# Neighbourhood attention in a hybrid encoder layer: values as the stationary operand, output transposed, two heads side by side

## The chip, the cores and the metric

The kernel runs on one core of one Trainium2 chip. The metric is the device time of one execution in microseconds (us), the median of several runs. The engines are TensorE (PE in the profile, PEld its weight loads), VectorE (DVE), ScalarE (ACT), GpSimd (POOL) and SyncE (SP, which here only starts DMA transfers). They run their own programs and wait for each other through semaphores.

## The reference, cut to what matters

One encoder layer on 1024 tokens of width 1024 in f32. The tokens are a grid of 16 rows by 64 columns. After an RMS norm and a combined projection, 4 heads do differential attention and 8 heads of width 64 do neighbourhood attention:

```python
# per grid row r: the 8 key rows rs..rs+7 around it, and of these 16 columns around each query
s = jnp.einsum('bhcd,bhicjd->bhcij', q_r, k_win).astype(jnp.float32) * scale
s = s + bias.transpose(0, 2, 1, 3)[None]
p = jax.nn.softmax(s.reshape(B, NA_HEADS, GRID_W, kr * NA_COLS), axis=-1)
...
return jnp.einsum('bhcij,bhicjd->bhcd', p.astype(v_win.dtype), v_win)
...
x = x + jnp.concatenate([o_diff, o_na], axis=-1) @ w_out[l]
```

After that come a cross attention into 256 memory tokens, a top-4-of-32 mixture of experts and a last norm. The change touches the neighbourhood attention and the projection by `w_out` behind it.

## The kernel before, in words

The order of work is: norm and transposed activations `hT` (features on partitions); differential attention, one trip of a loop per head; neighbourhood attention, one trip per pair of heads (4 trips, `NA_PAIRS`); the projection by `w_out` over 8 tiles of 128 tokens (the mix); memory attention; routing; the experts. Each engine has a program of its own, written out by hand, and each runs in its own order; every count of a semaphore is written out too.

One trip of the neighbourhood loop projects K and Q of the pair (L693), V (L701, its first half before and its second half after the first two score steps), splits Q and K into high and low parts, and then works through 16 steps u: token tile t = u // 2 and head c2 = u % 2. A tile of 128 queries (two grid rows) sees a window of 512 or 576 keys (`na_window`): tiles 0, 1, 6 and 7 have 512 (4 chunks of 128), tiles 2 to 5 have 576 (5 chunks, the last half empty). Per step:

- TensorE, `scores(u)` (L765, through L707 and L709): two score matmuls of 512 keys, or four of 288, into bank 0-1 or 2-3.
- VectorE, `add_bias(u)` (L1416, instruction L1424): adds the bias table, writes `sp[:, u % 4]` and takes the row's maximum; `negate_max` (L1430).
- ScalarE: Exp in place in `sp` with the row's sum (L1179); then `copy_turned(u - 1)` (L1174).
- TensorE, `turn(u)` (L776, L784): transposes the weights chunk by chunk into banks 4-5. There is one place for it, so turn(u) waits for the copy of u - 1.
- ScalarE, `copy_turned(u)`: the transposed weights into `pT2[:, u % 2]`.
- TensorE, `weigh(u)` (L787, L794): per chunk one matmul with the weights of 128 keys by 128 queries stationary and V (64 columns) moving, into bank 6 or 7.
- VectorE: `invert_sum` (L1434, 1/sum) and `normalise` (L1439: the bank times 1/sum per partition, into `mix[:, t]`, tokens on partitions).

TensorE's order is turn(u), scores(u + 2), weigh(u - 1). VectorE's is add_bias(u), invert_sum(u - 3), negate_max(u), normalise(u - 3). ScalarE's is Exp(u), copy_turned(u - 1). An f32 matmul of this kernel is two records in the profile; a transpose is one.

In the mix VectorE scales the four differential heads of a tile (`mix_scale`, L1458), TensorE transposes all eight 128-wide blocks of the tile into banks 0-1 (`mix_turn`, L811, L816), VectorE copies them to `hT` times a gain (`mix_copy`, L1461, L1463), and TensorE multiplies by `w_out` (L834, 16 matmuls of 512 columns). mix_turn(t + 1) runs ahead of the matmuls of t and waits for mix_copy(t).

On SyncE's queue the load of the last three blocks of `w_out` waits for the last scores (L391), and three loads for the memory attention wait for the last weigh (L393 to L396).

Of the kernel before, what the change touches and what calls it, by code (L numbers as in the profile page):

```python
# [19 lines left out]
ALU = mybir.AluOpType  # L20
# [3 lines left out]
P = 128  # L24
D = 1024
S = 1024
KD = D // P
# [97 lines left out]

NA_EDGE = 14 * GRID_W
# [3 lines left out]
def encoder_layer(nc, x, mem, norm_mix_g, w_in, lambda_q1, lambda_k1, lambda_q2, lambda_k2, subln_g, rpb,  # L130
# [3 lines left out]
    with ctx:  # L134
# [29 lines left out]
        mixg = sb("mixg", [P, KD])  # L164
# [19 lines left out]

        r0, r1, r2 = (arena[:, i * 8192:(i + 1) * 8192] for i in range(3))
# [12 lines left out]
        mix = r2.rearrange("p (t n) -> p t n", t=NT)  # L198
# [6 lines left out]
        acomb = xn[:, 2, :]  # L205
        v_sb = c(S, "p (t n) -> p t n", t=NT)
# [6 lines left out]
        junk = c(P)  # L213
        sub_ms = c(DIFF_HEADS * NT)
# [76 lines left out]
        setup = stage_sems(sem, "setup", "vec_cleared vec_in lam_in mem_in wmkv_in rpb_zero rpb_in bias_made small_in "  # L291
                 "vecT_made vecT_copied mkv_made mkv_copied alibi_made lam_dots lam_exp ident_made pads_zero kz_zero")
        norms = [stage_sems(sem, f"norm{i}", "squared rinv scaled turned copied") for i in range(3)]
        na = stage_sems(sem, "na", "w_in tab_in proj proj_copied split scores biased exp turned turned_copied out out_copied")
# [24 lines left out]
        def _(sp_):  # L319
# [73 lines left out]
            sp_.wait_ge(na["out"], 16 * NA_PAIRS)  # L393
# [88 lines left out]
        def _(pool):  # L482
# [11 lines left out]
            for a, vector in enumerate((lambda_q1, lambda_k1, lambda_q2, lambda_k2)):  # L494
                pool.dma_start(lamv[:, a, :], vector[0:1, :].to_broadcast([P, HD])).then_inc(setup["lam_in"], 16)
# [32 lines left out]
            pool.wait_ge(diff["comb"], NT * DIFF_HEADS)  # L528
            pool.memset(sp[:, :, 576:640], 0.0).then_inc(setup["pads_zero"], 1)
# [117 lines left out]
        def _(pe):  # L647
# [112 lines left out]
            with pe.Fori(0, NA_PAIRS) as i:  # L760
                project_keys(i, na)
                project_values(0, na)
                pe.wait_ge(na["split"], i * SPLITS + SPLITS)

                def scores(u):  # L765
                    t, c2 = divmod(u, 2)
                    first, width, _ = na_window(t)
                    b = 2 * (u % 2)
                    if u >= 2:
                        pe.wait_ge(na["biased"], i * 16 + u - 1)  # L770
                    at, w = na_place(width)
                    for a in range(0, width, w):
                        last = score(bank(b, 2)[:, at + a:at + a + w], c2, t, first + a, w)
                    last.then_inc(na["scores"], 1)

                def turn(u):  # L776
                    chunks = -(-na_window(u // 2)[1] // P)
                    if u == 0:
                        pe.wait_ge(na["proj_copied"], i * COPIES + COPIES)
                    pe.wait_ge(na["exp"], i * 16 + u + 1)  # L780
                    if u >= 1:
                        pe.wait_ge(na["turned_copied"], i * 16 + u)
                    for a in range(chunks):
                        last = pe.transpose(bank(4, 2)[:, a * P:(a + 1) * P], sp[:, u % 4, a * P:(a + 1) * P], ident[:, :])  # L784
                    last.then_inc(na["turned"], 1)

                def weigh(u):  # L787
                    t, c2 = divmod(u, 2)
                    first, width, _ = na_window(t)
                    chunks = -(-width // P)  # L790
                    pe.wait_ge(na["turned_copied"], i * 16 + u + 1)
                    pe.wait_ge(na["out_copied"], i * 16 + u - 1 + BANKS)
                    for a in range(chunks):
                        last = pe.matmul(bank(6 + u % 2)[:, 0:HD], pT2[:, u % 2, a * P:(a + 1) * P],  # L794
                                         v_sb[:, first // P + a, c2 * HD:(c2 + 1) * HD], start=(a == 0), stop=(a == chunks - 1))
                    last.then_inc(na["out"], 1)

                scores(0)
                scores(1)
                project_values(1, na)  # L800
                for u in range(16):
                    turn(u)
                    if u + 2 < 16:
                        scores(u + 2)
                    if u >= 1:
                        weigh(u - 1)
                weigh(15)
            pe.wait_ge(na["out_copied"], NA_PAIRS * 16 + BANKS)


            def mix_turn(t):  # L811
                pe.wait_ge(mixed["scaled"], t + 1)
                if t >= 1:
                    pe.wait_ge(mixed["copied"], t)
                for k in range(KD):
                    last = pe.transpose(bank(0, 2)[:, k * P:(k + 1) * P], mix[:, t, k * P:(k + 1) * P], ident[:, :])  # L816
                last.then_inc(mixed["turned"], 1)
# [8 lines left out]
            for t in range(NT):  # L826
                if t + 1 < NT:
                    mix_turn(t + 1)
                pe.wait_ge(mixed["copied"], t + 1)
                if t >= 2:  # L830
                    pe.wait_ge(mixed["added"], t - 1)
                for n in range(2):
                    for k in range(KD):
                        last = pe.matmul(bank(4 + 2 * (t % 2) + n), hT[:, k, t * P:(t + 1) * P],  # L834
                                         wout[k][:, n * HALF:(n + 1) * HALF], start=(k == 0), stop=(k == KD - 1))
                last.then_inc(mixed["made"], 1)
                if t >= 1:
                    norm1_turn(t - 1)
# [225 lines left out]
        def _(act):  # L1064
# [210 lines left out]
        def vector_program(dve):  # L1275
# [18 lines left out]
            dve.memset(mixg[:, :], 1.0)  # L1294
            link(dve.memset(lam[:, 4:6], 0.0))
            link(dve.tensor_scalar(mixg[:, 0:DIFF_HEADS], vecT[:, G_SUB:G_SUB + 1].to_broadcast([P, DIFF_HEADS]),
                                   1.0 - LAM_INIT, None, ALU.mult))

            dve.wait_ge(setup["lam_in"], 64)
# [102 lines left out]
            dve.wait_ge(setup["small_in"], 32)  # L1402
            dve.wait_ge(setup["pads_zero"], 1)
            rows_all = 2 * NA_TABLE // GRID_W
            with dve.Fori(0, NA_PAIRS) as i:
                link.enter(i, 1 + 4 + 16 + 16)
# [49 lines left out]
            def mix_scale(t):  # L1456
                v = mix[:, t, 0:DIFF_HEADS * P].rearrange("p (h v) -> p h v", h=DIFF_HEADS)
                dve.tensor_tensor(v, v, sub_rs.rearrange("p (h t o) -> p h t o", h=DIFF_HEADS, o=1)[:, :, t, :]  # L1458
                                  .to_broadcast([P, DIFF_HEADS, P]), ALU.mult).then_inc(mixed["scaled"], 1)

            def mix_copy(t):  # L1461
                dve.wait_ge(mixed["turned"], t + 1)
                dve.tensor_tensor(hT_tile(t), bank(0, 2).rearrange("p (k n) -> p k n", k=KD),  # L1463
                                  mixg[:, :].rearrange("p (k o) -> p k o", o=1).to_broadcast([P, KD, P]),
# [232 lines left out]
```

## Time and profile before

| | |
|---|---|
| Time, median of 3 runs | 2688.22 us (2687.23 to 2689.35) |
| The profiled execution's own time | 2690.88 us |
| Its span, first to last instruction | 2689.1 us |
| TensorE busy | 2555.5 us, 95% of the span |
| VectorE busy | 922.9 us, 34% |
| ScalarE busy | 583.6 us, 22% |
| GpSimd busy | 357.6 us, 13% |
| Mean granted TensorE clock | 0.979 of full speed |
| Neighbourhood attention, 4 trips | 388.0 to 692.1 us |
| The mix, up to the next stage's first matmul | 692.1 to 819.75 us |

A busy time counts overlapping instructions of one engine once. The span lies 1.8 us below the execution's own time, and the execution 2.7 us above the median; parts of it are read as parts of 2690.88 us, and a difference of two kernels is carried over to the median.

### The profile page before, as it was taken

The page shows a single profiled execution, that of the slowest core. Times are in us where ns is not written, and L with a number is a line of the kernel's source. Part 1 is how long each engine was busy: PE and PEld are TensorE (multiplying, and loading weights), DVE is VectorE, ACT ScalarE, POOL GpSimd, SP SyncE. Part 2 cuts the span into 40 slices and gives each one's busy share as a digit, 9 for nine tenths or more (in the row PEclk, how much of TensorE's full clock was granted, in tenths as well). Part 3 has the DMA queues.
Part 4 walks back from the last instruction along what each step waited for, and adds up shares of the span by engine and source line. Part 5 has one row for each costly group of instructions (what it writes and reads, how often), then busy time and mean ns, then how long its engine had stood idle before and what let it go on. Part 6 is the DMA issues. An engine that isn't in the chain of part 4 may idle for free.

```text
span 2689.1 us, 42117 instructions
## 1 busy us (share of the span) xinstructions
PE 2555.5 (95%) x15033; PEld 1983.8 (74%) x15034; DVE 922.9 (34%) x2223; ACT 583.6 (22%) x1099; POOL 357.6 (13%) x526
## 2 busy tenths in 40 slices
PE   7999999999998949999999999999999999999994
PEld 4766677777654748878877787868887887788782
DVE  3553554444321522332322333323223332323332
ACT  4543453433212400110110011111101110011111
POOL 3000000000000240211211121212111111111122
PEclk9999999999999959999999999999999999999997
DMA  5101121010101253996976899979677986877974
GB/s 187 43 18 41 41 58 47 25 45 22 57 0 63 110 181 125 335 320 224 328 246 231 282 331 322 319 274 307 237 258 255 314 309 230 284 255 272 322 261 146
DMA packets 254606, 519.36 MB, mean 193 GB/s; under 512 B 40945, under 2 KB 67281, under 8 KB 254561
## 3 DMA queue, kind: packets, MB, share of 16 engines
q1 hardware_dynamic: 236416, 476.42, 49.8%
q0 software_dynamic: 18144, 42.36, 6.9%
q8 instruction: 26, 0.43, 0.1%
q14 instruction: 20, 0.16, 0.0%
HBM read 489.17 MB, written 44.78 MB: 199 GB/s over the span
## 4 chain that ended last, share of the span: by engine, by line
PE 82%; SPq 10%; issue 4%; DMA 2%; ACT 1%; DVE 1%; POOL 1%; DVEq 0%; POOLq 0%; ACTq 0%
PE PS L986 39%; PE PS L996 16%; SPq L356 9%; PE PS L834 4%; PE PS L693 4%; PE PS L1005 4%; PE PS L970 2%; PE PS L701 2%; PE PS L794 2%; PE PS L784 1%; PE PS L849 1%; PE PS L894 1%; PE PS L652 1%; PE PS L919 1%; PE PS L709 1%
## 5 line engine op out<-in xcount | busy, mean ns | idle before, releaser
L986 PE MATMUL PS<-hT,arena 128*128 128x128 f32 (+2 forms) x8192 | 1051.9, 291 | 14.2 <-issue 14.2
L986 PEld LDWEIGHTS PS<-hT,arena 128*128 128x128 f32 x8192 | 1046.7, 191 | 24.9 <-issue 24.9
L996 PE MATMUL PS<-arena,work 128*128 128x512 f32 x1024 | 450.0, 592 | 0.0
L1236 ACT ACTIVATE hT<-hT 128x192 f32<-128x192 f32 x256 | 92.9, 363 | 1462.3 <-DVE hT L1591 1462.3
L1589 DVE TENSOR_SCALAR hT<-PS,b1T 128x192 f32<-128x192 f32 x256 | 107.0, 418 | 711.9 <-PE PS L986 711.9
L996 PEld LDWEIGHTS PS<-arena,work 128*128 128x128 f32 x1024 | 190.1, 190 | 214.3 <-issue 214.3
L693 PE MATMUL PS<-hT,arena 128*128 128x512 f32 x512 | 221.6, 593 | 5.5 <-DMA arena<-in_w_in 3.7
L693 PEld LDWEIGHTS PS<-hT,arena 128*128 128x128 f32 x512 | 96.6, 190 | 124.9 <-issue 120.6
L578 POOL DMA_INDIRECT total<-hT x32 | 52.0, 1625 | 969.6 <-DVE hT L1611 969.6
L1603 DVE SCALAR_TENSOR_TENSOR hT<-PS,hT 128x512 f32<-128x512 f32 x64 | 48.1, 751 | 344.2 <-PE PS L996 344.2
L701 PEld LDWEIGHTS PS<-arena,hT 128*128 128x128 f32 x1024 | 116.8, 192 | 4.5 <-issue 3.8
L701 PE MATMUL PS<-arena,hT 128*128 128x128 f32 x1024 | 116.9, 275 | 0.0
L1591 DVE TENSOR_SCALAR hT<-PS,b1T 128x192 f32<-128x192 f32 x256 | 104.6, 408 | 0.0
L1005 PE MATMUL PS<-arena,work 128*64 128x512 f32 x448 | 99.2, 595 | 0.0
L970 PEld LDWEIGHTS PS<-ident,work 128*128 128x128 f32 x528 | 62.9, 143 | 48.0 <-issue 47.7
L1353 DVE CUSTOM_DVE_ANT_0 work<-PS,work 128x1024 f32<-128x1024 f32 x64 | 78.4, 1225 | 56.4 <-PE PS L709 50.9
L707 PE MATMUL PS<-k_high,q_parts 128*128 128x512 f32 (+1 forms) x224 | 89.4, 403 | 8.5 <-DVE st L1359 8.5
L1582 DVE SCALAR_TENSOR_TENSOR work<-hT 128x192 f32<-128x192 f32 x256 | 91.8, 359 | 8.8
L1581 DVE TENSOR_TENSOR hT<-hT 128x192 f32<-128x192 f32 x256 | 89.5, 349 | 0.0
L502 POOL TENSOR_SCALAR st<-st 128x1 f32<-128x1 f32 x34 | 14.5, 427 | 551.4 <-ACT work L1071 517.8
L834 PE MATMUL PS<-arena,hT 128*128 128x512 f32 x192 | 85.0, 592 | 0.0
L970 PE MATMUL PS<-ident,work 128*128 128x128 f32 x528 | 69.8, 276 | 13.6 <-DMA work<-h_rows,hT 13.6
(184 smaller groups left out, 2327.3 us busy)
## 6 DMA issues: line engine op xcount, KB each, us to landing
arena<-in_w SPq DMA_DIRECT2D x128, 2048.0 KB, 12.6
arena<-in_w SPq DMA_DIRECT2D x32, 4096.0 KB, 17.7
work<-in_b SPq DMA_DIRECT2D x32, 512.0 KB, 18.4
arena<-in_w_in SPq DMA_DIRECT2D x24, 512.0 KB, 5.2
work<-na_bias SPq DMA_DIRECT2D x4, 1472.0 KB, 6.1
total<-xres SPq DMA_DIRECT2D x9, 512.0 KB, 3.6
xres<-in_x SPq DMA_DIRECT2D x8, 512.0 KB, 11.8
h_rows<-work SPq DMA_DIRECT2D x8, 512.0 KB, 2.8
```

Of the source, the lines that this page charges most:

```text
L356: sp_.dma_start(na_bias[:, bass.ds(q + half * HD, 1), first:first + n * GRID_W] .rearrange("h a (r c) -> h (a r) c", r=n), src).then_inc(s ...
L693: last = pe.matmul(bank(2 * j + n), wqkv[:, j, k, :], hT[:, k, n * HALF:(n + 1) * HALF], start=(k == 0), stop=(k == KD - 1))
L701: last = pe.matmul(bank(4 + n)[:, t * P:(t + 1) * P], hT[:, k, (4 * n + t) * P:(4 * n + t + 1) * P], wqkv[:, 2, k, :], start=(k == 0), sto ...
L834: last = pe.matmul(bank(4 + 2 * (t % 2) + n), hT[:, k, t * P:(t + 1) * P], wout[k][:, n * HALF:(n + 1) * HALF], start=(k == 0), stop=(k == ...
L970: last = pe.transpose(b[:, (2 * kk + a) * P:(2 * kk + a + 1) * P], xg[:, a, k * P:(k + 1) * P], ident[:, :])
L986: last = pe.matmul(bank(m % 2)[:, g * CAP:g * CAP + cols], buf[:, k, g, (m % 4) * P:(m % 4 + 1) * P], xT[:, k, 0:cols], start=(k == 0), st ...
L996: last = pe.matmul(bank(2 + h), actT[:, k, 0:P], wD[:, k, h * HALF:(h + 1) * HALF], start=(k == 0), stop=(k == KF - 1))
L1005: last = pe.matmul(bank(6)[h * CAP2:(h + 1) * CAP2, :], actT[:, k, P:CAP], wD[:, k, h * HALF:(h + 1) * HALF], start=(k == 0), stop=(k == K ...
L1236: act.activation(ep[:, m % 2, 2, :], ep[:, m % 2, 0, :], ACT.Sigmoid, scale=ALPHA).then_inc(ns["sig"], 1)
L1582: dve.scalar_tensor_tensor(out=actT[:, m, :], in0=ep[:, m % 2, 1, :], scalar=1.0 - LIMIT, in1=ep[:, m % 2, 3, :], op0=ALU.max, op1=ALU.mul ...
L1589: dve.tensor_scalar(ep[:, m % 2, 1, :], bank(m % 2)[:, CAP:2 * CAP], b1T[:, bass.ds(e * 16 + 8 + m, 1)], 1.0 + LIMIT, ALU.add, ALU.min)
L1591: dve.tensor_scalar(ep[:, m % 2, 0, :], bank(m % 2)[:, 0:CAP], b1T[:, bass.ds(e * 16 + m, 1)], LIMIT, ALU.add, ALU.min).then_inc(ns["gated ...
```

## The change

The weights are no longer stationary. `weigh(t)` does both heads of a tile: per chunk and head, V (128 keys by 64 columns) is stationary and the transposed weights (128 queries) move, and the output is the transposed one, head 0 on partitions 0 to 63 and head 1 on 64 to 127 of bank 7. As queries now lie along the free axis, 1/sum can't be a per-partition factor any more: VectorE makes `inverse` = identity times 1/sum (128 x 128), a matmul with a stationary matrix of ones (128 x 64) spreads it over the partitions into the second part of bank 7, and VectorE copies that to SBUF and multiplies the output by it, into `mixT`, which is in the form that the projection wants. So the mix transposes and copies four blocks per tile and not eight. The transposed weights now have two places in banks 4 to 6 (`na_turned`) and four in SBUF (`pT4`); the output has one bank where it had two.

TensorE's order is now turn(u), scores(u + 2), and for even u from 2 on weigh(u // 2 - 1); after turn(15) comes weigh(7).

```diff
+NA_CHUNKS = -(-(NA_ROWS + 1) * GRID_W // P)
+        def na_turned(u, at, n):
+            first = at if u % 2 == 0 else 2 * HALF - P + at
+            return bank(4, 3)[:, first:first + n]
...
-        mix = r2.rearrange("p (t n) -> p t n", t=NT)
+        mix = r2[:, 0:4096].rearrange("p (t n) -> p t n", t=NT)
+        mixT = r2[:, 4096:8192].rearrange("p (k n) -> p k n", k=NA_PAIRS)
+        c4 = carver(xn.rearrange("p a n -> p (a n)"), 3 * D)
+        pT4 = c4(4 * NA_CHUNKS * P, "p (a n) -> p a n", a=4)
+        inverse = c4(4 * P, "p (a n) -> p a n", a=4)
+        ones_na = junk[:, 0:HD]
...
-            sp_.wait_ge(na["out"], 16 * NA_PAIRS)
+            sp_.wait_ge(na["out"], NT * NA_PAIRS)
...
-                pool.dma_start(lamv[:, a, :], ...).then_inc(setup["lam_in"], 16)
+                pool.dma_start(lamv[:, a, :], ...).then_inc(setup["small_in"], 16)
...
             pool.wait_ge(diff["comb"], NT * DIFF_HEADS)
+            link(pool.memset(ones_na, 1.0))
             pool.memset(sp[:, :, 576:640], 0.0).then_inc(setup["pads_zero"], 1)
...
@@ TensorE, in turn(u) @@
-                    if u >= 1:
-                        pe.wait_ge(na["turned_copied"], i * 16 + u)
-                    for a in range(chunks):
-                        last = pe.transpose(bank(4, 2)[:, a * P:(a + 1) * P], sp[:, u % 4, a * P:(a + 1) * P], ident[:, :])
+                    order = list(range(chunks)) if u % 2 == 0 else [*range(1, chunks), 0]
+                    if u >= 2:
+                        pe.wait_ge(na["turned_copied"], i * 16 + u - 1)
+                    for a in order:
+                        if a == order[-1] and u >= 1 and (u % 2 or chunks == NA_CHUNKS):
+                            pe.wait_ge(na["turned_copied"], i * 16 + u)
+                        last = pe.transpose(na_turned(u, a * P, P), sp[:, u % 4, a * P:(a + 1) * P], ident[:, :])
...
@@ TensorE @@
-                def weigh(u):
-                    t, c2 = divmod(u, 2)
+                def weigh(t):
                     first, width, _ = na_window(t)
                     chunks = -(-width // P)
-                    pe.wait_ge(na["turned_copied"], i * 16 + u + 1)
-                    pe.wait_ge(na["out_copied"], i * 16 + u - 1 + BANKS)
+                    pe.wait_ge(na["turned_copied"], i * 16 + 2 * t + 2)
+                    pe.wait_ge(na["out_copied"], i * NT + t + BANKS)
                     for a in range(chunks):
-                        last = pe.matmul(bank(6 + u % 2)[:, 0:HD], pT2[:, u % 2, a * P:(a + 1) * P],
-                                         v_sb[:, first // P + a, c2 * HD:(c2 + 1) * HD], start=(a == 0), stop=(a == chunks - 1))
+                        for c2 in range(2):
+                            pe.matmul(bank(7)[c2 * HD:(c2 + 1) * HD, 0:P], v_sb[:, first // P + a, c2 * HD:(c2 + 1) * HD],
+                                      pT4[:, (2 * t + c2) % 4, a * P:(a + 1) * P], start=(a == 0), stop=(a == chunks - 1))
+                    pe.wait_ge(na["inverted"], i * 16 + 2 * t + 2)
+                    for c2 in range(2):
+                        last = pe.matmul(bank(7)[c2 * HD:(c2 + 1) * HD, P:2 * P], ones_na, inverse[:, (2 * t + c2) % 4, :],
+                                         start=True, stop=True)
                     last.then_inc(na["out"], 1)
...
-                    if u >= 1:
-                        weigh(u - 1)
-                weigh(15)
+                    if u >= 2 and u % 2 == 0:
+                        weigh(u // 2 - 1)
+                weigh(NT - 1)
...
@@ TensorE, in mix_turn(t) @@
-                if t >= 1:
-                    pe.wait_ge(mixed["copied"], t)
-                for k in range(KD):
-                    last = pe.transpose(bank(0, 2)[:, k * P:(k + 1) * P], mix[:, t, k * P:(k + 1) * P], ident[:, :])
+                if t >= 2:
+                    pe.wait_ge(mixed["copied"], t - 1)
+                for k in range(DIFF_HEADS):
+                    last = pe.transpose(bank(t % 2)[:, k * P:(k + 1) * P], mix[:, t, k * P:(k + 1) * P], ident[:, :])
...
@@ TensorE, in the projection: the stationary operand @@
-hT[:, k, t * P:(t + 1) * P]
+(hT[:, k, :] if k < DIFF_HEADS else mixT[:, k - DIFF_HEADS, :])[:, t * P:(t + 1) * P]
...
@@ ScalarE @@
-                    if u >= 2:
-                        act.wait_ge(na["out"], i * 16 + u - 1)
+                    if u >= 4:
+                        act.wait_ge(na["out"], i * NT + u // 2 - 1)
-                    act.activation(pT2[:, u % 2, 0:w], bank(4, 2)[:, 0:w], ACT.Copy).then_inc(na["turned_copied"], 1)
+                    act.activation(pT4[:, u % 4, 0:w], na_turned(u, 0, w), ACT.Copy).then_inc(na["turned_copied"], 1)
...
@@ VectorE, setup @@
-            dve.memset(mixg[:, :], 1.0)
-            dve.wait_ge(setup["lam_in"], 64)
+            dve.wait_ge(setup["small_in"], 96)
...
@@ VectorE @@
                 def invert_sum(u):
-                    dve.wait_ge(na["out"], i * 16 + u + 1)
+                    dve.wait_ge(na["exp"], i * 16 + u + 1)
                     return link.mark(dve.reciprocal(rinv[:, u % 4:u % 4 + 1], rsum[:, u % 4:u % 4 + 1]))
-                def normalise(u, inverted):
-                    t, c2 = divmod(u, 2)
+                def spread_inverse(u, inverted):
                     link.need(inverted)
-                    dve.tensor_scalar(mix[:, t, bass.ds(HALF + c2 * HD + i * P, HD)], bank(6 + u % 2)[:, 0:HD],
-                                      rinv[:, u % 4:u % 4 + 1], None, ALU.mult).then_inc(na["out_copied"], 1)
+                    if u >= 4:
+                        dve.wait_ge(na["out"], i * NT + u // 2 - 1)
+                    dve.tensor_scalar(inverse[:, u % 4, :], ident[:, :], rinv[:, u % 4:u % 4 + 1], None,
+                                      ALU.mult).then_inc(na["inverted"], 1)
+                def normalise(t):
+                    dve.wait_ge(na["out"], i * NT + t + 1)
+                    turned = mixT[:, bass.ds(i, 1), t * P:(t + 1) * P].rearrange("p a n -> p (a n)")
+                    link(dve.tensor_copy(turned, bank(7)[:, P:2 * P]))
+                    dve.tensor_tensor(turned, bank(7)[:, 0:P], turned, ALU.mult).then_inc(na["out_copied"], 1)
                 for u in range(16):
                     biased = add_bias(u)
-                    if u >= 3:
-                        inverted = invert_sum(u - 3)
+                    if u >= 2:
+                        inverted = invert_sum(u - 2)
                     negate_max(u, biased)
-                    if u >= 3:
-                        normalise(u - 3, inverted)
-                for u in range(13, 16):
-                    normalise(u, invert_sum(u))
+                    if u >= 2:
+                        spread_inverse(u - 2, inverted)
+                    if u >= 5 and u % 2:
+                        normalise((u - 5) // 2)
+                for u in (14, 15):
+                    spread_inverse(u, invert_sum(u))
+                normalise(NT - 2)
+                normalise(NT - 1)
...
@@ VectorE, in mix_copy(t): four blocks from bank(t % 2) @@
-                dve.tensor_tensor(hT_tile(t), bank(0, 2).rearrange("p (k n) -> p k n", k=KD),
+                dve.tensor_tensor(hT_tile(t)[:, 0:DIFF_HEADS, :], bank(t % 2).rearrange("p (k n) -> p k n", k=DIFF_HEADS),
```

The first wait on `out_copied` in a kernel run is fed by a count of 2 (`BANKS`) that VectorE adds at the start, so weigh(t) of a trip passes its wait once normalise(t - 1) of the same trip is done.

## Rows read from the trace of the kernel before

**Rows 1.** The page: the chain that ended last, share of the span by line
```profile
PE PS L986 39%; PE PS L996 16%; SPq L356 9%; PE PS L834 4%; PE PS L693 4%; PE PS L1005 4%; PE PS L970 2%; PE PS L701 2%; PE PS L794 2%; PE PS L784 1%; PE PS L849 1%; PE PS L894 1%; PE PS L652 1%; PE PS L919 1%; PE PS L709 1%
```

**Rows 2.** Chain that ended last, whole span, one pair: start us, us, what
```profile
499.80 7.16 PE PS L701 x64
...
540.17 27.52 PE PS L693 x64
```

**Rows 3.** The same chain from 500 to 540 us, the second pair
```profile
511.38 0.63 PE PS L784 x4
...
516.48 0.84 PE PS L794 x8
...
519.46 0.55 PE PS L784 x5
520.01 0.13 PE PS L707
...
520.55 1.06 PE PS L794 x10
...
532.66 0.23 PE PS L707
```

**Rows 4.** VectorE in order of time, one head of the second pair
```profile
516.66 0.76 DVE L1424 CUSTOM_DVE_ANT_0 work<-PS,work 128x576 f32<-128x576 f32 x1 [0.83 <-PE PS L709]
...
517.35 0.16 DVE L1434 RECIPROCAL st<-st 128x1 f32<-128x1 f32 x1
517.47 0.15 DVE L1430 TENSOR_SCALAR st<-st 128x1 f32<-128x1 f32 x1
```

**Rows 5.** VectorE groups by line and shape
```profile
L1517 DVE TENSOR_TENSOR arena<-arena 128x128 f32<-128x128 f32 x8 | 2.3, 293 | 0.3
...
L1293 DVE TENSOR_SCALAR b1T<-b1T 128x256 f32<-128x256 f32 x1 | 0.3, 295 | 0.0
L1288 DVE COPY vecT<-PS 128x128 f32<-128x128 f32 x1 | 0.3, 291 | 15.8 <-PE PS L659 15.8
```

**Rows 6.** ScalarE group, by line and shape
```profile
L1174 ACT ACTIVATE arena<-PS 128x512 f32<-128x512 f32 x32 | 18.7, 583 | 4.0 <-PE PS L784 3.5
```

**Rows 7.** The chain from 1059 to 1150 us, in the experts
```profile
1059.63 6.87 PE PS L996 x16
...
1067.38 7.02 PE PS L1005 x32
1074.39 28.78 PE PS L986 x256
...
1118.66 28.59 PE PS L986 x256
```

**Rows 8.** TensorE's weight loads there, in order of time
```profile
1067.31 0.20 PEld L1005 LDWEIGHTS PS<-arena,work 128*64 128x64 f32 x4 [0.17 <-DVE hT L1603]
```

**Rows 9.** The chain from 684 to 714 us, end of attention and projection
```profile
690.25 1.87 PE PS L794 x16
...
692.65 0.70 DVE arena L1458
...
694.59 1.24 DVE hT L1463
695.82 0.14 issue
...
697.90 14.35 PE PS L834 x32
712.25 0.87 PE PS L816 x8
```

**Rows 10.** Busy time from 695 to 699.2 us: PE, PEld, DVE, ACT, POOL; PEclk; DMA
```profile
695.00:699.20 4.20, 3.24 (x10) 2.43 (x11) 2.63 (x3) 0.00 (x0) 0.00 (x0) 0.59 1.04 394
```

**Rows 11.** VectorE in order of time, start of the first pair
```profile
394.65 3.22 DVE L1409 TENSOR_TENSOR work<-work 128x2944 f32<-128x2944 f32 x1 [6.63 <-POOL work L529]
```

**Rows 12.** All engines in order of time, start of the kernel
```profile
5.97 0.57 POOL L497 DMA_DIRECT2D work<-in_col_mask  x1
```

More of the change, by code:

```diff
@@ L163, in encoder_layer @@
         vecT = sb("vecT", [P, P])
-        mixg = sb("mixg", [P, KD])
+        mixg = sb("mixg", [P, DIFF_HEADS])
         b1T = sb("b1T", [P, 4 * P])
@@ L290, in encoder_layer @@
         tile_in = [sem(f"tile_in{t}") for t in range(NT)]
-        setup = stage_sems(sem, "setup", "vec_cleared vec_in lam_in mem_in wmkv_in rpb_zero rpb_in bias_made small_in "
+        setup = stage_sems(sem, "setup", "vec_cleared vec_in mem_in wmkv_in rpb_zero rpb_in bias_made small_in "
                  "vecT_made vecT_copied mkv_made mkv_copied alibi_made lam_dots lam_exp ident_made pads_zero kz_zero")
         norms = [stage_sems(sem, f"norm{i}", "squared rinv scaled turned copied") for i in range(3)]
-        na = stage_sems(sem, "na", "w_in tab_in proj proj_copied split scores biased exp turned turned_copied out out_copied")
+        na = stage_sems(sem, "na", "w_in tab_in proj proj_copied split scores biased exp inverted turned turned_copied out out_copied")
         diff = stage_sems(sem, "diff", "w_in proj proj_copied split scores biased exp comb turned turned_copied out out_copied squared meansq")
@@ L494, in _ @@
             for a, vector in enumerate((lambda_q1, lambda_k1, lambda_q2, lambda_k2)):
-                pool.dma_start(lamv[:, a, :], vector[0:1, :].to_broadcast([P, HD])).then_inc(setup["lam_in"], 16)
+                pool.dma_start(lamv[:, a, :], vector[0:1, :].to_broadcast([P, HD])).then_inc(setup["small_in"], 16)
             pool.dma_start(brt[:, :], b_router[0:1, :].to_broadcast([P, E])).then_inc(setup["small_in"], 16)
@@ L804, in _ @@
                         scores(u + 2)
-                    if u >= 1:
-                        weigh(u - 1)
-                weigh(15)
-            pe.wait_ge(na["out_copied"], NA_PAIRS * 16 + BANKS)
+                    if u >= 2 and u % 2 == 0:
+                        weigh(u // 2 - 1)
+                weigh(NT - 1)
+            pe.wait_ge(na["out_copied"], NA_PAIRS * NT + BANKS)
             def mix_turn(t):
                 pe.wait_ge(mixed["scaled"], t + 1)
-                if t >= 1:
-                    pe.wait_ge(mixed["copied"], t)
-                for k in range(KD):
-                    last = pe.transpose(bank(0, 2)[:, k * P:(k + 1) * P], mix[:, t, k * P:(k + 1) * P], ident[:, :])
+                if t >= 2:
+                    pe.wait_ge(mixed["copied"], t - 1)
+                for k in range(DIFF_HEADS):
+                    last = pe.transpose(bank(t % 2)[:, k * P:(k + 1) * P], mix[:, t, k * P:(k + 1) * P], ident[:, :])
                 last.then_inc(mixed["turned"], 1)
@@ L833, in _ @@
                     for k in range(KD):
-                        last = pe.matmul(bank(4 + 2 * (t % 2) + n), hT[:, k, t * P:(t + 1) * P],
+                        last = pe.matmul(bank(4 + 2 * (t % 2) + n),
+                                         (hT[:, k, :] if k < DIFF_HEADS else mixT[:, k - DIFF_HEADS, :])[:, t * P:(t + 1) * P],
                                          wout[k][:, n * HALF:(n + 1) * HALF], start=(k == 0), stop=(k == KD - 1))
@@ L1293, in vector_program @@
             link(dve.tensor_scalar(b1e[:, :, 1, :], b1e[:, :, 1, :], 1.0, None, ALU.add))
-            dve.memset(mixg[:, :], 1.0)
             link(dve.memset(lam[:, 4:6], 0.0))
-            link(dve.tensor_scalar(mixg[:, 0:DIFF_HEADS], vecT[:, G_SUB:G_SUB + 1].to_broadcast([P, DIFF_HEADS]),
+            link(dve.tensor_scalar(mixg[:, :], vecT[:, G_SUB:G_SUB + 1].to_broadcast([P, DIFF_HEADS]),
                                    1.0 - LAM_INIT, None, ALU.mult))
-            dve.wait_ge(setup["lam_in"], 64)
+            dve.wait_ge(setup["small_in"], 96)
             for a in range(2):
@@ L1401, in vector_program @@
             dve.sem_inc(na["out_copied"], BANKS)
-            dve.wait_ge(setup["small_in"], 32)
+            dve.wait_ge(setup["small_in"], 96)
             dve.wait_ge(setup["pads_zero"], 1)
@@ L1405, in vector_program @@
             with dve.Fori(0, NA_PAIRS) as i:
-                link.enter(i, 1 + 4 + 16 + 16)
+                link.enter(i, 1 + 4 + 16 + 16 + NT)
                 dve.wait_ge(na["tab_in"], i * 16 + 16)
@@ L1456, in mix_scale @@
             def mix_scale(t):
-                v = mix[:, t, 0:DIFF_HEADS * P].rearrange("p (h v) -> p h v", h=DIFF_HEADS)
+                v = mix[:, t, :].rearrange("p (h v) -> p h v", h=DIFF_HEADS)
                 dve.tensor_tensor(v, v, sub_rs.rearrange("p (h t o) -> p h t o", h=DIFF_HEADS, o=1)[:, :, t, :]
@@ L1462, in mix_copy @@
                 dve.wait_ge(mixed["turned"], t + 1)
-                dve.tensor_tensor(hT_tile(t), bank(0, 2).rearrange("p (k n) -> p k n", k=KD),
-                                  mixg[:, :].rearrange("p (k o) -> p k o", o=1).to_broadcast([P, KD, P]),
+                dve.tensor_tensor(hT_tile(t)[:, 0:DIFF_HEADS, :], bank(t % 2).rearrange("p (k n) -> p k n", k=DIFF_HEADS),
+                                  mixg[:, :].rearrange("p (k o) -> p k o", o=1).to_broadcast([P, DIFF_HEADS, P]),
                                   ALU.mult).then_inc(mixed["copied"], 1)
```

## Prediction

> **What bounds the kernel now.** I read first which line carries the chain that ended last. It is TensorE nearly everywhere, and the experts (L986, L996) hold more than half of the span; the change touches L794 and L784, some 3% [rows 1]. So the whole of the answer lies in two places, the neighbourhood loop and the mix, and what they lose or gain moves the rest as a block. The four trips of the loop repeat: from the end of the second half of the V projection (499.80 + 7.16 = 506.96) to the next trip's first projection (540.17) are 33.21 us [rows 2]. Inside them TensorE runs almost without a gap: five transposes 0.55, the scores of 576 keys four times 0.13 = 0.53 (of 512 keys twice 0.23 = 0.47), ten weigh records 1.06, eight 0.84 [rows 3]. A tile of five chunks thus takes 2 x (0.55 + 0.53 + 1.06) = 4.28 us, all of it TensorE; four transposes are 0.44. VectorE and ScalarE keep up, with idle time in each step.
>
> **TensorE's own work.** A weigh record now has 128 moving columns and not 64. The V projection has such records, 64 in 7.16 us, 0.11 each [rows 2]; a record of 64 columns takes 0.106 now (1.06 / 10) [rows 3]. Run one after the other, the new ones would gain nothing. But the two heads write separate halves of the partitions with 64 stationary columns, and this kernel already does that at L1005: 32 records of 512 columns in 7.02 us, where L996 takes 6.87 for 16 of the same width [rows 7], and four weight loads of 64 columns are done in 0.20 us [rows 8]. So two heads cost the time of one, and a step of two records is 0.11: 0.88 or 1.10 us per tile, where there are 1.68 or 2.12 now. The spreading matmuls add two such steps, 0.22. Going to half-width work and back isn't free: L1005 takes 7.02 - 6.87 = 0.15 too much, and the group behind it 28.78 against 28.59, 0.19 [rows 7]. Out of a stall the 0.15 gives way to a start-up of 0.19 (four transposes after idle time 0.63 against 0.44 [rows 3]). A visit to weigh is then 0.15 + 0.88 + 0.22 + 0.19 = 1.44 us without a stall, 1.48 (four chunks) or 1.70 (five) behind one.
>
> The 0.34 per visit is the dearest term in it, 32 visits or 10.9 us. The Trainium skill (TensorEngine Tiling (Array Packing), Key Properties) has a rule for it: changing the tiling mode drains TensorE. By that rule both ends are paid, as in the rows; were neither, the sum would be lower by the 32 x 0.19 that I count at the far end.
>
> **The wait that is added.** Bank 7 is now the only output bank, and weigh(t) waits for normalise(t - 1), which clears it. VectorE reaches normalise(t - 1) only after add_bias(2t + 3), reciprocal, negate and spread_inverse(2t + 1), and add_bias(2t + 3) needs scores(2t + 3). TensorE has between scores(2t + 3) and weigh(t) only turn(2t + 2) and scores(2t + 4), 0.55 + 0.53 = 1.08 us of cover. VectorE's path: the bias starts at 516.66, 0.18 after the scores end at 516.48 [rows 3, 4]; from there to the negation's start 0.81 and its 0.15 [rows 4]; the identity times 1/sum (128 columns from SBUF) lies between the 0.15 of one column [rows 4] and the 0.295 of 256 [rows 5], I take 0.23; the copy out of the bank 0.29 and the multiplication 0.29, both as 128-column rows have them [rows 5]; and 0.14 until TensorE starts again [rows 9]. That is 0.18 + 0.96 + 0.23 + 0.58 + 0.14 = 2.09 us, less cover 1.08: TensorE stands for about 1.0 us, before start-up, at nearly every tile. Queued behind the waiting weigh are turn(2t + 3) and scores(2t + 5), so ScalarE's next copy and VectorE's next bias come late too, and the loop closes on itself: the stall can't be worked off.
>
> From one weigh's end to the next the time is a turn, a scores, 2.09 and a stalled visit. t = 1: 0.44 + 0.53 + 2.09 + 1.48 = 4.54. t = 2, 3, 4: 0.55 + 0.53 + 2.09 + 1.70 = 4.87 each. t = 5: 0.55 + 0.47 + 2.09 + 1.70 = 4.81. t = 6: 0.44 + 0.47 + 2.09 + 1.48 = 4.48. t = 7 has one turn ahead, whose copy it needs: 0.44 + 0.14 + 0.58 [rows 6] + 0.14 + 1.48 = 2.78; weigh(14) of the old order covered that copy. The start: turn(2) ends 5.05 us after 506.96 now [rows 3] and no longer waits for ScalarE's copy, of whose 0.58 some 0.45 goes; then 0.53 + 1.44, so 6.57. Sum 6.57 + 4.54 + 14.61 + 4.81 + 4.48 + 2.78 = 37.8 against 33.2: **4.6 us more per trip, 18.3 in four**. The freed ScalarE wait of one transposition place gives no more, as TensorE hardly waited there.
>
> **The mix.** From the last weigh (690.25 + 1.87 = 692.12) to the projection's first matmul (697.90) are 5.78 us [rows 9], a bare chain. New: copy and multiplication with their waits 0.7, scale 0.70, 0.14, four transposes 0.63, half of the eight-block copy (1.24, so some 0.69), 0.14 = 3.0; the second tile's transposes no longer wait for the first copy, and lie beside it. That is 2.8 less. The clock had fallen there (mean 0.59 [rows 10]), and the first 32 projection matmuls took 14.35 against 2 x 6.87 [rows 7, 9]; it may fall at another place, between 0.6 less and 1.1 more, I take 0.2 more. Six later tiles save four transposes each, half of 0.87 [rows 9]: 2.6. **The mix: 5.2 less.**
>
> **At nothing, with their cover.** GpSimd's memset of the ones delays VectorE's table addition of the first trip, already held by GpSimd [rows 11], by one short instruction, under the 27.52 us of the first projections [rows 2]; bare it would cost a few tenths. VectorE's first wait takes in two more small transfers, issued by 6.5 us [rows 12], before the transposed vectors that it waits for ahead of them; bare, 1 us. SyncE's load of the last `w_out` blocks still goes after scores(15), now further from the end; its three loads behind the last weigh are wanted over 100 us later. Fewer mix copies free VectorE beside a bound TensorE.
>
> **The sum.** 2690.88 + 18.3 - 5.2 = 2704.0 for the profiled execution, and with 13.1 on the median of 2688.22, **2701 us**, 0.5% slower. Bounds: far switch cost nothing, -6; the identity product at 0.15 or 0.295, and link waits between VectorE's instructions 0 to 0.15, times six stalls and four trips, -2 to +5; the clock in the mix -1 to +1. So 2692 to 2708 for this case alone.
>
> **The rivals.** *The wait is covered* (chance 0.09): VectorE gets to normalise(t - 1) while TensorE is still in its turn and scores, because some part of its path is shorter or TensorE later than I read. It decides at 2.09 against 1.08. Then t = 2 takes 2 x 0.55 + 2 x 0.53 + 1.66 = 3.82 and not 4.87; the six stalled tiles together give back 7.1 us a trip, a trip is 2.5 us shorter than before, and with the mix the kernel takes 2688 - 10 - 5 = 2673. For it: VectorE is busy only a third of the span. Against it: the bias and the negation alone take 0.96 + 0.18 of the 1.08. The Trainium skill (TensorEngine Tiling (Array Packing), When to Use Tiling) recommends this very swap where the moving side has 64 columns, at up to twice the speed; by that rule alone weigh would fall by some 23 us and the kernel to 2660. The same page (PSUM Bottleneck) warns that tiling doesn't speed up the emptying of PSUM, which is what my stall is.
>
> *The halves run one after the other* (0.08): different V and weights in each half could spoil what L1005 shows, where both halves share a stationary tile. Each visit then costs 9 + 2 steps of 0.11 more, 1.2 x 32 = 39: 2740. Against it: the loads there are separate instructions and also overlap [rows 8].
>
> *The clock falls in the stalls* (0.05): as after the gap at the mix [rows 10]. TensorE's 28 us a trip of this part at half clock in a third of the time would add 9 x 4 = 37: 2738. Against it: the longest stall is 1.7 us between 2.8 us of work.
>
> *It comes to nothing* (0.08): hand-overs cheaper than counted, both bounds at their low ends together; 2688 to 2693.
>
> **How the numbers follow.** Forecast 0.70, the four rivals 0.30. Two runs of this kernel can be told apart from about 0.2%, 5.4 us. Slower by more: 0.70 + 0.08 + 0.05 less the low end of the first, 0.80; within: 0.11; faster: 0.09. The range leaves out the covered wait below and the two dear rivals above, with a margin for small costs not seen: 2691 to 2714.
>
> **What would show it.** The trips' starts lie 80.6 us apart, where now four trips take 388.0 to 692.1, 76.0 each. TensorE waits for VectorE's multiplication out of bank 7 about 1 us in seven of eight visits; ten-record pairs of weigh take 1.1 us. VectorE's copy and multiplication take 0.29 each. The mix's first matmul comes 3 us after the last weigh, its tiles 0.44 apart less. I am wrong if TensorE doesn't wait for VectorE there, or if the two heads' records follow each other at 0.11.

## The result and the profile after

The changed kernel takes 2698.66 us (median of 7 runs, 2696.2 to 2700.64) where the kernel before takes 2688.27 in the same session: a ratio of 1.0038, interval 1.0028 to 1.0049, 10.4 us slower. The profiled execution is one of 2700.11 us with a span of 2698.3, 9.2 above the span of before. The page's engine row, against the busy times in the table of before:

```profile
PE 2540.1 (94%) x15129; PEld 1954.7 (72%) x15130; DVE 930.1 (34%) x2286; ACT 585.6 (22%) x1099; POOL 357.6 (13%) x527
```

TensorE is busy for 15 us less and the profiled execution is 9 us longer: the time is in waits. The chain that ended last shows where (start us, us, what), over the whole span:

```profile
387.39 27.73 PE PS L704 x64
...
467.29 27.66 PE PS L704 x64
...
547.11 27.66 PE PS L704 x64
...
626.94 27.66 PE PS L704 x64
...
710.15 14.75 PE PS L852 x32
725.35 13.73 PE PS L852 x32
740.39 13.73 PE PS L852 x32
...
829.79 13.74 PE PS L868 x32
```

The trips of the neighbourhood loop start 79.8 to 79.9 us apart (387.39, 467.29, 547.11, 626.94), where they were 76.0. The last weigh, with its spreading matmuls, ends at 706.79. So the loop takes 319.4 us against 304.1, **15.3 more**; from its end to the next stage's first matmul (829.79) are 123.0 against 127.6, **4.6 less**. The loop starts 0.6 earlier and the rest is 0.9 shorter than before. That isn't put down to the change: the first load of the chain took 9.25 us in this execution and 10.05 in that of before, and in the experiments below the start of the loop scatters by more than 2 us. 15.3 - 4.6 - 1.5 = 9.2.

One tile in the middle of the second trip, from the same chain asked from 505 to 550 us. In the middle of a trip all of before's lines were TensorE's [rows 3]; now the chain leaves TensorE at each tile:

```profile
525.71 0.70 PE PS L798 x5
...
526.81 0.14 PE PS L720
526.95 0.03 issue
...
527.13 0.14 DVE work L1442
...
527.90 0.07 DVE st L1452
527.98 0.01 DVE st L1448
...
528.11 0.07 DVE arena L1458
...
528.33 0.30 DVE arena L1464
...
528.65 0.30 DVE arena L1465
528.96 0.04 issue
529.00 1.31 PE PS L808 x20
530.31 0.22 PE PS L812 x4
530.53 0.70 PE PS L798 x5
```

The first line is where the tile before leaves its visit to weigh. Read from the second: the score matmuls end at 526.95 (this is scores(2t + 3)); VectorE's bias (L1442) starts at 527.13 and goes over into the reciprocal (L1452) and negation (L1448); the identity times 1/sum (L1458), the copy (L1464) and the multiplication (L1465) out of bank 7 follow, and 0.04 after the last of them TensorE starts the 20 weigh records, which take 1.31, and the 4 spreading records, 0.22. From 526.95 to 529.00 are 2.05 us. TensorE's own work in between isn't on the chain; how long it stood is in the groups by line and shape of one trip (504 to 545 us):

```profile
L808 PE MATMUL PS<-arena 128*64 128x128 f32 x128 | 8.5, 278 | 6.2 <-DVE arena L1465 6.2
...
L1458 DVE TENSOR_SCALAR arena<-ident,st 128x128 f32<-128x128 f32 x16 | 4.6, 286 | 0.3
...
L1464 DVE COPY arena<-PS 128x128 f32 x7 | 2.0, 291 | 0.7 <-PE PS L812 0.7
L1465 DVE TENSOR_TENSOR arena<-PS,arena 128x128 f32 x7 | 2.0, 291 | 0.2
```

The idle time in front of weigh is 6.2 us in a stretch with seven visits, all of it up to VectorE's multiplication L1465. The first of them, t = 0, has no wait; the other six stand for 0.88 to 1.55 us. So do all four trips, by the waits of TensorE's matmuls over the whole loop (us in total, times, longest):

```profile
PE PS L808 <- DVE arena L1465: 25.1, 24, 1.5
```

That is six visits of eight. In the eighth, t = 7, TensorE waits for ScalarE's copy of the last transposed weights (L1193), 3.3 us in four trips.

The end of the loop and the start of the mix, from the chain there; VectorE's copy and multiplication of the last tile and its scaling of the mix (L1487) stand between the last spreading matmuls and the first transposes of the mix (L834):

```profile
706.55 0.24 PE PS L812 x4
...
706.91 0.30 DVE arena L1464
...
707.45 0.69 DVE arena L1487
...
708.27 1.88 PE PS L834 x8
```

### The profile page after: what moved, and what is told of

It reads as the page before. It is cut to its first block, busy times and chain, and to the rows that moved or that the text cites. A ratio compares the mean times of both kernels' runs of the same rounds, so it can differ in the third digit from the quotient of the medians.

```text
span 2698.3 us, 42433 instructions
## 1 busy us (share of the span) xinstructions
PE 2540.1 (94%) x15129; PEld 1954.7 (72%) x15130; DVE 930.1 (34%) x2286; ACT 585.6 (22%) x1099; POOL 357.6 (13%) x527
## 4 chain that ended last, share of the span: by engine, by line
PE 80%; SPq 10%; issue 5%; DMA 2%; DVE 1%; ACT 1%; POOL 0%; DVEq 0%; POOLq 0%; ACTq 0%
PE PS L1005 39%; PE PS L1015 16%; SPq L366 9%; PE PS L852 4%; PE PS L704 4%; PE PS L1024 4%; PE PS L989 2%; PE PS L712 2%; PE PS L808 1%; PE PS L868 1%; PE PS L913 1%; PE PS L798 1%; PE PS L663 1%; PE PS L938 1%; PE PS L879 1%
## 5 line engine op out<-in xcount | busy, mean ns | idle before, releaser
L1005 PE MATMUL PS<-hT,arena 128*128 128x128 f32 (+2 forms) x8192 | 1051.5, 292 | 13.9 <-issue 13.9
L1005 PEld LDWEIGHTS PS<-hT,arena 128*128 128x128 f32 x8192 | 1046.3, 192 | 24.8 <-issue 24.8
L704 PE MATMUL PS<-hT,arena 128*128 128x512 f32 x512 | 221.7, 594 | 3.5 <-ACT vmem L1118 1.8
L704 PEld LDWEIGHTS PS<-hT,arena 128*128 128x128 f32 x512 | 96.8, 190 | 123.1 <-issue 121.0
L1024 PE MATMUL PS<-arena,work 128*64 128x512 f32 x448 | 99.2, 596 | 0.0
L720 PE MATMUL PS<-k_low,q_parts 128*128 128x512 f32 (+1 forms) x224 | 80.8, 365 | 0.0
```

The lines of the kernel that those rows point to most:

```text
L704: last = pe.matmul(bank(2 * j + n), wqkv[:, j, k, :], hT[:, k, n * HALF:(n + 1) * HALF], start=(k == 0), stop=(k == KD - 1))
L1005: last = pe.matmul(bank(m % 2)[:, g * CAP:g * CAP + cols], buf[:, k, g, (m % 4) * P:(m % 4 + 1) * P], xT[:, k, 0:cols], start=(k == 0), st ...
L1024: last = pe.matmul(bank(6)[h * CAP2:(h + 1) * CAP2, :], actT[:, k, P:CAP], wD[:, k, h * HALF:(h + 1) * HALF], start=(k == 0), stop=(k == K ...
```

## The experiments

Each kernel ran beside the kernel before on the same chip; the median of before was 2689.24 us beside e1 to e4 and 2690.21 beside e5 to e8. "A trip" is the distance between the starts of two trips in the chain of its profile: 76.0 before, 79.8 changed.

**e1_early: VectorE clears the bank one step earlier.**

```diff
-                    if u >= 5 and u % 2:
-                        normalise((u - 5) // 2)
+                    if u >= 4 and u % 2 == 0:
+                        normalise((u - 4) // 2)
```

> The changed kernel with one thing moved: VectorE does normalise(t - 1) at step 2t + 2, right after spread_inverse(2t), and not at step 2t + 3 behind the next bias. Theory (the single output bank is cleared late, because VectorE's order puts a bias, a negation and a spreading ahead of it): out of the second step's path, the 0.62 us of copy and multiplication fit beside turn and scores (1.08 us), TensorE's wait in front of weigh goes for t = 1 to 6, a trip falls from 36.9 to about 31 us, the kernel by about 24 us to 2675, below the kernel before. Rival 1 (the half-width visits themselves are dear, the wait only shows where they end): the trip stays near 37, less than 5 us gained. Rival 2 (a wait for ScalarE's copies takes its place): trips of about 34, the kernel about 2687.

Measured: 2673.73 us, ratio to before 0.9943 (0.9929 to 0.9957), 25 us below the changed kernel's 2698.66; a trip is 73.8, by the chain over the whole span of its profile:

```profile
386.06 27.73 PE PS L704 x64
...
459.96 27.66 PE PS L704 x64
...
533.77 27.66 PE PS L704 x64
```

Its chain in the second trip stays on TensorE:

```profile
516.60 0.70 PE PS L798 x5
...
519.00 1.24 PE PS L808 x20
520.25 0.22 PE PS L812 x4
520.47 0.70 PE PS L798 x5
```

and for the weigh matmuls and their weight loads together, over all trips, what they stood idle for (us in total, times):

```profile
  issue: 6.2, 28
  DVE arena L1465: 4.0, 4
  ACT arena L1193: 3.3, 4
```

From the transposes at 516.60, behind one weigh, to those at 520.47, behind the next, are 3.87 us, where the changed kernel needs 4.82 (525.71 to 530.53). The first two of the three idle lines are the weight loads'; of the matmuls' own 24 waits for L1465 none is left, and what is left to them are the four for ScalarE's copy at the end of a trip, the same 3.3 us as in the changed kernel. Both rivals fall: the half-width visits aren't where the loss lay, and ScalarE's copies put no wait of that size in its place. The two kernels do the same work, and by the profiles 24 of the 25 us are the loop's (four trips, 6.0 each); 1.2 are the mix's, where the clock stayed at full speed in e1's profile and fell in the changed kernel's. So the loss and some 14 us more hung on the place of two instructions.

**e2_two_copies: more on VectorE's path.**

```diff
                     link(dve.tensor_copy(turned, bank(7)[:, P:2 * P]))
+                    dve.tensor_copy(junk[:, HD:P], bank(7)[:, P:P + HD])
```

> The changed kernel with a second copy of 64 columns out of bank 7, for nothing, between VectorE's copy and its multiplication, some 0.22 us. Theory (these instructions lie on the loop's path at seven tiles of eight): 0.22 x 7 x 4 = 6 us more than the changed kernel, 2705. Rival (TensorE waits for something else that ends at the same time): no more than 1 us.

Measured: 2703.6 us, 4.9 more than the changed kernel in another session; a trip is 80.6, 0.8 more, 3.2 in four. The rival (no more than 1 us) falls. The copy takes 0.22 us, but part of it fills the gap in which the multiplication waited for the copy before it, as e2's VectorE work in order of time shows (start us, us, line):

```profile
525.55 0.29 DVE L1464 COPY arena<-PS 128x128 f32 x1
525.88 0.23 DVE L1465 COPY work<-PS 128x64 f32<-128x64 f32 x1
526.02 0.28 DVE L1466 TENSOR_TENSOR arena<-PS,arena 128x128 f32 x1
```

From the copy's start to the multiplication's are 0.47 us and not 0.32 (528.33 to 528.65 in the changed kernel), 0.15 more; 0.8 / 0.15 is between five and six tiles a trip, and six wait. The theory's place is right; its size was counted without the overlap, and at seven tiles.

**e3_no_inverse_copy: less on it.**

```diff
-                link.enter(i, 1 + 4 + 16 + 16 + NT)
+                link.enter(i, 1 + 4 + 16 + 16)
...
-                    link(dve.tensor_copy(turned, bank(7)[:, P:2 * P]))
-                    dve.tensor_tensor(turned, bank(7)[:, 0:P], turned, ALU.mult).then_inc(na["out_copied"], 1)
+                    dve.tensor_tensor(turned, bank(7)[:, 0:P], ident[:, :], ALU.mult).then_inc(na["out_copied"], 1)
```

> The changed kernel without VectorE's copy of the spread 1/sum out of bank 7; the multiplication takes the identity matrix in its place, so the output leaves out the softmax's division (TensorE still does the spreading matmuls). Theory: 0.32 us less on the loop's path, seven times in four trips, 9 us less than the changed kernel, 2690. Rival: no more than 1 us.

A trip is 77.9, 1.95 less, which is 0.32 at six tiles; four trips give 7.8 of the 9 expected, and the 24 waits of TensorE for VectorE's multiplication fall from 25.1 us to 17.3. The whole kernel took 2654.71, far less, but that isn't this wait: from the stage behind the mix (819.28) to the end its profile has 1833 us where the changed kernel has 1868.5. Other values reach the router, and the experts' work shrinks: by the groups from 1000 to 2600 us, L1024, the part for rows above 128, has 352 records against 416, which is 14 of the 35.5 us. The group of the changed kernel from 1000 to 2600 us, and below it the same of e3:

```profile
L1024 PE MATMUL PS<-arena,work 128*64 128x512 f32 x416 | 92.1, 596 | 0.0
```

In e3:

```profile
L1024 PE MATMUL PS<-arena,work 128*64 128x512 f32 x352 | 78.0, 595 | 0.0
```

Over the whole stretch behind the mix another 14 us are gone from L1005, where 512 records of 160 moving columns have become records of 128. So of kernels that change the values only the trips can be compared.

**e4_early_heads_apart and e8_one_half: what two halves at once are worth.** In e4:

```diff
-                    for a in range(chunks):
-                        for c2 in range(2):
+                    for c2 in range(2):
+                        for a in range(chunks):
```

and in e8 besides, both heads into the same half of the array:

```diff
-                            pe.matmul(bank(7)[c2 * HD:(c2 + 1) * HD, 0:P], ...
+                            pe.matmul(bank(7)[0:HD, 2 * c2 * P:(2 * c2 + 1) * P], ...
```

> The kernel of e1_early with the order of the weigh matmuls turned: all chunks of head 0, then all of head 1. Theory (two halves run at once only where their records stand next to each other): of 8 or 10 steps of 0.11 us 16 or 20 become, a trip is 7 to 8 us longer than in e1_early, the kernel 28 to 32 us longer, near 2705. Rival (neighbouring heads gain nothing, or the engine pairs them over its queue anyway): the same time as e1_early.

> The kernel of e1_early with both heads' weigh matmuls in the same half of the array, head 1 behind head 0 and into other columns of bank 7; nobody reads head 1's output, so half of the neighbourhood attention's result is left out (the work is all there; what the experts do depends on the data, so only the trips count). Theory (what the swap would be without two halves at once): 8 or 10 steps more of 0.11 us in each visit, 0.99 on average, a trip 7.9 us longer than in e1_early, 38.8 against 30.9. Rival (in e4 the halves hardly overlapped either, and what was lost there is all that there is): a trip of 35, as e4_early_heads_apart.

Measured: e4 takes 2691.0 us, ratio to before 1.0005 (0.9996 to 1.0014); a trip is 77.9, 4.1 more than in e1. In e8 a trip is 80.9, 7.1 more (a single run, 2719.0 us). Neither theory nor rival of e4 had its size; e8's theory had 7.9, and its rival (35, as e4) falls. The chain of e8 shows a four-chunk tile in one half, 1.78 us for 15 of its 16 records, where e1 takes 1.02 for all (507.88 in its chain):

```profile
520.92 1.78 PE PS L808 x15
```

and in e4 the records of the two heads, and the spreading ones behind them, run over each other at their seam:

```profile
517.35 1.18 PE PS L808 x13
518.53 0.06 PE PS L812
518.59 0.05 PE PS L808
518.64 0.06 PE PS L812
```

There L812, the spreading matmul, stands among the last records of L808, head 1's, though it comes after them in the program: one head's spreading goes to the half whose weigh records are all through. So part of the work of one half runs beside the other's even with the heads apart. Weighing and spreading of four chunks take 1.73 us in e4 and 2.11 in e8, of five chunks 2.16 and 2.55: about 0.38 kept a visit, whatever its length. That fits an overlap at the seams alone, as far ahead as TensorE reaches in its program; how far that is, no run varied. Of the 7.1 us a trip that the two halves are worth (28 in all), 4.1 are lost. Without the two halves the changed order of operands would lose even with e1's order on VectorE: e8's trip is 80.9, the old one 76.0.

**e5_mid and e6_end: the price of going to half width and back.** Into e1, in e5 ahead of the spreading matmuls and in e6 behind them:

```diff
+                    pe.transpose(bank(7)[:, 3 * P:4 * P], ident[:, :], ident[:, :])
```

> The kernel of e1_early with one transpose of the identity (full width, into unused columns of bank 7) between the weigh matmuls and the two spreading matmuls of each visit: half-width work is left and entered once more per tile. Its pair is e6_end, where the same transpose stands behind the spreading matmuls. Theory (each round trip between full and half width costs 0.34 us, as at L1005): 0.11 + 0.34 = 0.45 us per tile, 32 tiles, 14 us more than e1_early, 2688. Rival (the 0.34 at L1005 is something else, a wait for VectorE or the first load): 0.11 x 32 = 3.5 us, as e6_end.

> The kernel of e1_early with the same full-width transpose behind the spreading matmuls, where the next work is full width anyway. Both theories: 0.11 us per tile, 3.5 us in all, 2677; what e5_mid takes beyond this is the price of one more round trip, 32 times.

Measured: 2686.48 and 2679.04 us; trips of 76.5 and 74.45. The difference is 2.06 us a trip by the profiles, 0.26 for each of eight more round trips, and 7.4 us by the medians, 0.23 each of 32. In e5's chain the transpose (L810) takes 0.26 and the four records behind it (L813) 0.37, together 0.30 more than the 0.11 and 0.22 that they take in a stream:

```profile
512.69 0.26 PE PS L810
512.95 0.37 PE PS L813 x4
```

So the price is real, and the rival (only 0.11 per tile) falls, but it is 0.23 to 0.30 and not the 0.34 taken from L1005. e6 alone costs 5.3 us over e1 by the medians and 2.6 by the trips, about 0.08 for each transpose. Of the rest, 1.7 lie in the mix, whose first 32 projection matmuls take 15.68 us in e6's profile and 15.70 in e5's, with the clock below full speed, against 14.00 in e1's; and before was 1.0 slower in that session.

**e7_two_banks: the other way to take the wait away.**

```diff
-            first = at if u % 2 == 0 else 2 * HALF - P + at
-            return bank(4, 3)[:, first:first + n]
+            return bank(4, 2)[:, at:at + n]
...
-                    pe.wait_ge(na["out_copied"], i * NT + t + BANKS)
+                    pe.wait_ge(na["out_copied"], i * NT + t - 1 + BANKS)
...
-                            pe.matmul(bank(7)[c2 * HD:(c2 + 1) * HD, 0:P], ...
+                            pe.matmul(bank(6 + t % 2)[c2 * HD:(c2 + 1) * HD, 0:P], ...
```

> The changed kernel with VectorE's order as it is, but with two output banks (6 and 7 by turns, so that weigh(t) waits for normalise(t - 2)) and, as the room must come from somewhere, one place for the transposed weights as in the kernel before. Theory (the single output bank is the wait): it goes; a smaller one for ScalarE's copy of the step before comes, some 0.5 us at every second turn; a trip about 33.7 us against 36.9, the kernel 12 to 13 us below the changed one, 2686. Rival (VectorE is simply too slow for this scheme, wherever it stands): the trip stays near 37.

Measured: 2689.53 us, ratio 1.0001 (0.9991 to 1.001); a trip is 77.3, 2.6 less than changed where 3.2 were expected. The rival (near 37 still) falls. TensorE's wait for VectorE is gone, and in the middle of a trip the chain now goes through ScalarE's copy of the transposed weights (L1190) at each tile:

```profile
521.35 0.71 PE PS L795 x5
...
522.14 0.71 ACT arena L1190
522.86 0.14 issue
522.99 0.74 PE PS L795 x5
```

From the end of one transposition (521.35 + 0.71 = 522.06) to the start of the next (522.99) are 0.93 us. Score matmuls fill 0.53 of them, so TensorE stands for 0.4, near the 0.5 expected. What was missed is how often: its transposes wait for L1190 36 times in four trips, nine times a trip and not at every second turn, 16.9 us in all. With eight banks the two places of the transposed weights and two output banks don't both fit; e1 keeps the former and doesn't need the latter.

## Why the prediction was right, point by point

**The added wait was the answer, at its place and near its size.** Per visit the prediction had 2.09 us from scores to weigh; measured 2.05. Its pieces are less exact. The identity product takes 0.286 and not 0.23, though the copy starts 0.22 after it; between the copy's and the multiplication's start are 0.32 and not 0.29; and TensorE followed the multiplication after 0.04, not 0.14. From one weigh's end to the next, predicted and measured in the second trip: t = 1 4.54 and 4.44, t = 2 to 4 4.87 and 4.82, t = 5 4.81 and 4.68, t = 6 4.48 and 4.35, t = 7 2.78 and 2.73. The first visit ends 6.27 us after the V projection, not 6.57; 0.19 of that is the way back to full width, which I counted into each visit and which falls behind its end. Together 36.9 against 37.8; another 0.14 a trip, the last way back, falls into the next projection (L704, 27.66 against 27.52 [rows 2]). So the sum for the loop, 18.3, was 3.0 too high. The terms behind it, each by a few hundredths to a tenth at a visit, are, first, the way back to full width, taken at 0.19 from the experts and 0.15 here (five transposes 0.70 after a visit against 0.55 [rows 3]; e5 and e6 give 0.23 to 0.30 for the round trip that I put at 0.34); second, the bias of the 512-key tiles, which I took as long as that of 576; third, the 0.14. Where the prediction says what would show it, it has TensorE waiting for VectorE in seven of eight visits; its own sum has six, and six is what came. The Trainium skill (TensorEngine Tiling (Array Packing), Key Properties) says that a change of tiling mode drains TensorE. e5 against e6 agrees in that a change costs time, 0.26 us a round trip in the trips.

**Two heads at once.** Predicted from L1005: two records in 0.11. Measured: behind a stall 20 records take 1.31 and 16 take 1.09, in a stream 1.24 and 1.02 (e1), so four records more are 0.22, 0.11 a pair; e8 shows the other case. Here the halves have different stationary tiles and different moving data, and it makes no difference.

**The mix.** Predicted 5.2 less, measured 4.6. A tile is 15.04 us (725.35 to 740.39) against 15.48, so the 0.44 per tile held. The first projection matmul comes 3.36 us after the last weigh and not 3.0, and the first 32 take 14.75 where they took 14.35. The clock fell here too. TensorE had stood from 706.79 to 708.27; from 709 to 711 us the granted clock was 0.50, the lower of its two levels, and from 712 on 1.00. The means over 705 to 710 and 710 to 714 us (columns as in [rows 10]):

```profile
705.00:710.00 5.00, 3.04 (x28) 2.58 (x28) 2.44 (x6) 0.32 (x1) 0.00 (x0) 0.84 0.66 228
710.00:714.00 4.00, 4.00 (x8) 1.79 (x8) 1.23 (x3) 0.00 (x0) 0.00 (x0) 0.78 1.04 383
```

It fell early enough to catch the transposes (L834, eight of the first two tiles, 1.88 us), where I had put four at full speed, the copy and a hand-over, 0.63 + 0.69 + 0.14 = 1.46. So the 0.2 that I had added for the clock was too little by some 0.6: that is the term of the mix that failed. e1, whose clock was full there, bears the rest out, with 2.90 us from the last weigh to the first projection matmul (681.41 to 684.31) and 14.00 for the first 32.

**The edits put at nothing** show nothing: VectorE's and SyncE's waits moved no line of the chain ahead of the loop.

**The total.** The terms gave 18.3 - 5.2 = 13.1; measured are 15.3 - 4.6 = 10.7. Both were too large, one as a loss and one as a gain, so the errors of 3.0 and 0.6 partly cancel: the total is nearer than the loop's term, and that much is luck.

**The rivals.** The covered wait didn't come, but e1_early is that rival made true by hand: the prediction gave it 2673, and it takes 2673.7. The rival's 3.82 us per five-chunk tile reads 3.87 there. That the totals meet so closely is in part luck: the trips came out 2.2 us shorter than before where the rival had 2.5, and the mix 5.8 us shorter where it had 5. The 2660 that the prediction gives by the faster swap alone didn't come, even without the wait. Serial halves cost 7.1 us a trip in e8 where the rival said 39 / 4 = 9.8: e8's spreading matmuls are still in two halves, and a visit near the end of a trip lies beside VectorE's and ScalarE's last step. The clock stayed at full speed in the stalls of 0.88 to 1.55 us, by the row for 500 to 545 us (columns as in [rows 10]):

```profile
500.00:545.00 45.00, 37.02 (x359) 31.85 (x358) 22.53 (x94) 23.21 (x49) 0.00 (x0) 1.00 0.17 43
```

## What to carry to other kernels

When a change makes one buffer of two, write down, in the order of the engine that empties it, everything that stands between the last event it can react to and the emptying; compare that with what the waiting engine still has to do. Then ask whether the emptying can stand one step earlier: here two instructions moved turned 10 us of loss into some 15 of gain, with the same work. A second buffer can be dearer than the move, if its room is taken from another pair (e7). And when values change, compare stages and not totals, as the experts' work follows the data (e3).

## What the runs showed that was not expected

Whether the two halves of TensorE's array run side by side hangs on the order of the program: with each head's eight to ten records in one block, 4.1 us of the 7.1 a trip that the halves are worth were lost, and records of a later instruction of one half start before earlier ones of the other (e4). Going to half width and back costs 0.23 to 0.30 us beside a stream, less than the 0.34 that the experts' L1005 (L1024 in the changed kernel) shows; why it differs wasn't tried.
